# Three edits around the projections of a two-layer encoder: stores left running, a copy in place of products, clearings shared out

## What was changed

1. **Setup's stores.** SP no longer waits for the three stores at the end of the setup block. The waits move to where the data is next needed: before the loads of `mkT` and `mv` at the end of each projection, and into the block for uneven positions, which this input doesn't enter. The order of the stores is now memory layer 0, bias, memory layer 1. `kv_sb` and `ext_sb` get addresses above everything that the projection writes (`below_stores`). Among the loads the first memory weights go ahead of the positions, and `rel_sb` ahead of `x`.
2. **Straddling values.** The projection no longer makes `va_mid`. At the start of attention SP copies it out of `va` in two DMAs from SBUF to SBUF, 64 partitions and 192 KB each; PE waits for both before the first use.
3. **Seam.** 61 semaphores that are no longer used after the merge are cleared by SP near the end of its list in layer 0's retrieval. The 32 of the retrieval are cleared at the seam, dealt out to the five engines in turn: 7, 7, 6, 6, 6.

```
+RETRIEVAL_SEMS = ("row_free", "diag_full", "chosen", "ret_chain", "gap_ready", ...)
...
-            kv_sb = tmp("kv_sb", [P, L, 2, UNIT])
...
+            tmp("below_stores", [P, 42 * 256])
+            kv_sb = tmp("kv_sb", [P, L, 2, UNIT])
             ext_sb = tmp("ext_sb", [L * BH, EXT])
...
                     sp.dma_start(mem_sb[:, :, :], mem_t).then_inc(s_mem, 16)
+                    sp.dma_start(wm[:, 0, 0], w_mem[0, :, :, 0:MH * P]).then_inc(wm_in[0][0], 16)
                     sp.dma_start(pos_b[:, :], pos_in.to_broadcast((P, T))).then_inc(s_small, 16)
-                    sp.dma_start(wm[:, 0, 0], w_mem[0, :, :, 0:MH * P]).then_inc(wm_in[0][0], 16)
+                    sp.dma_start(rel_sb[:, :], relT).then_inc(s_rel, 16)
                     sp.dma_start(x[:, :, :], x_t).then_inc(s_x, 16)
                     sp.dma_start(gb[:, :, :], ln_in[None, :, :].to_broadcast((P, 2, D))).then_inc(s_gb, 16)
-                    sp.dma_start(rel_sb[:, :], relT).then_inc(s_rel, 16)
...
-                    sp.wait_ge(ext_done, 2)
-                    sp.dma_start(bias_d[0].rearrange("b (r e) -> b r e", r=P),
-                                 ext_sb[:, :].unsqueeze(1).to_broadcast((L * BH, P, EXT))).then_inc(s_ext, 16)
                     for l in range(L):
                         sp.wait_ge(kv_taken, KV_JOBS * (l + 1))
                         sp.dma_start(kv_d[l], kv_sb[:, l]).then_inc(kv_stored, 16)
+                        if l == 0:
+                            sp.wait_ge(ext_done, 2)
+                            sp.dma_start(bias_d[0].rearrange("b (r e) -> b r e", r=P),
+                                         ext_sb[:, :].unsqueeze(1).to_broadcast((L * BH, P, EXT))).then_inc(s_ext, 16)
                     sp.wait_ge(s_small, 48)
-                    sp.wait_ge(s_ext, 16)
-                    sp.wait_ge(kv_stored, 16 * L)
...
+            before = [s for name, s in layer_sems.items() if name not in RETRIEVAL_SEMS] if layer < L - 1 else []
...
             if layer < L - 1:
-                for s in layer_sems.values():
-                    nc.gpsimd.sem_clear(s)
+                engines = (nc.gpsimd, nc.vector, nc.scalar, nc.tensor, nc.sync)
+                for n, name in enumerate(RETRIEVAL_SEMS):
+                    engines[n % len(engines)].sem_clear(layer_sems[name])
                 nc.all_engine_barrier()
...
-        outs += [(va_mid[:, w, :], VA_W, NT + w) for w in range(NT - 1)]
...
                 ring.load_all(sp, lambda u: w_proj[layer, u], N_UNITS)
+
+                sp.wait_ge(kv_stored, 16 * L)
+                sp.wait_ge(rows_stored, 16)
                 sp.dma_start(mkT[:, :, :].rearrange("p h m -> p (h m)"), kv_d[layer, :, 0, :]).then_inc(kv_in, 16)
...
-                starts = [t * P for t in range(NT)] + [CHUNK + w * P for w in range(NT - 1)]
+                starts = [t * P for t in range(NT)]
...
             @block.sync
             def _(sp):
+
+                sp.dma_start(va_mid[0:CHUNK, :, :], va[CHUNK:P, 0:NT - 1, :]).then_inc(mid_in, 16)
+                sp.dma_start(va_mid[CHUNK:P, :, :], va[0:CHUNK, 1:NT, :]).then_inc(mid_in, 16)
                 for t in range(NT):
...
                     if kind == "A":
+                        if t == 1 and g == 0:
+                            pe.wait_ge(mid_in, 32)
...
                 sp.dma_start(gb[:, :, :], ln2[layer][None, :, :].to_broadcast((P, 2, D))).then_inc(gb_in, 16)
+
+                for done in settled:
+                    sp.sem_clear(done)
```

More of the change, by code:

```diff
@@ L53 @@
 SLOTS = 12
+RETRIEVAL_SEMS = ("row_free", "diag_full", "chosen", "ret_chain", "gap_ready", "gate_exp", "z_ready", "th_ready", "w_ready",
+                  "acc_free", "var2_ready", "rstd2_ready", "gb2_in", "wq_full0", "wq_full1", "wq1_full", "q_full0", "q_full1",
+                  "q_in_sbuf0", "q_in_sbuf1", "s_full0", "s_full1", "s_out0", "s_out1", "ln1_scaled", "ln1_gained",
+                  "x1_ready", "xT_turned", "xT_copied", "o_out", "ln1_done", "rstd1_done")
 OUT_ORDER = [(t, h) for t in range(NT) for h in range(2)]
@@ L347, in build @@
         with nc.If(is_uneven > 0):
-            any_positions_bias(nc, sem, pos_in, pos_cols, relT, bias_d)
+            any_positions_bias(nc, sem, s_ext, pos_in, pos_cols, relT, bias_d)
         row_in = [sem(f"row_in{r}") for r in range(SLOTS)]
@@ L366, in build @@
                     mv = att("mv", [P, MEM // P, MH * P])
-                    project(nc, layer, layer_sem, banks, y_hi, y_lo, kv_d, swap_halves, cosT, sinT,
+                    project(nc, layer, layer_sem, kv_stored, s_ext, banks, y_hi, y_lo, kv_d, swap_halves, cosT, sinT,
                             w_proj, projT, va, va_mid, vb, mkT, mv, ring, turn_and_split, unit_products)
@@ L374, in build @@
                       ring, turn_and_split, unit_products)
+            before = [s for name, s in layer_sems.items() if name not in RETRIEVAL_SEMS] if layer < L - 1 else []
             with ExitStack() as retrieval:
                 xT = retrieval.enter_context(nc.sbuf_tensor(f"xT{layer}", [P, DC, T], F32))
-                retrieve(nc, layer, layer_sem, row_in, psum, banks, x, xT, gb1, moments1, rstd1, stats1, var_eps1, stats_of, w_q, ident, alpha_ident, iota16, table_base,
+                retrieve(nc, layer, layer_sem, before, row_in, psum, banks, x, xT, gb1, moments1, rstd1, stats1, var_eps1, stats_of, w_q, ident, alpha_ident, iota16, table_base,
                          minus_half, uv_rows, ln2)
             if layer < L - 1:
-                for s in layer_sems.values():
-                    nc.gpsimd.sem_clear(s)
+                engines = (nc.gpsimd, nc.vector, nc.scalar, nc.tensor, nc.sync)
+                for n, name in enumerate(RETRIEVAL_SEMS):
+                    engines[n % len(engines)].sem_clear(layer_sems[name])
                 nc.all_engine_barrier()
@@ L390, in _, with any_positions_bias @@
                 sp.wait_ge(stored, 16)
-def any_positions_bias(nc, sem, pos_in, pos_cols, relT, bias_d):
+def any_positions_bias(nc, sem, rows_stored, pos_in, pos_cols, relT, bias_d):
     NR = 2 * CLIP + 1
@@ L550, in part, with project @@
         return self.hi[:, s, lo:hi], self.lo[:, s, lo:hi]
-def project(nc, layer, layer_sem, banks, y_hi, y_lo, kv_d, swap_halves, cosT, sinT,
+def project(nc, layer, layer_sem, kv_stored, rows_stored, banks, y_hi, y_lo, kv_d, swap_halves, cosT, sinT,
             w_proj, projT, va, va_mid, vb, mkT, mv, ring, turn_and_split, unit_products):
@@ L746, in attend @@
         turned, turned_out = layer_sem("probs_turned"), layer_sem("probsT_ready")
+        mid_in = layer_sem("va_mid_in")
         y_full, y_out = layer_sem("y_full"), layer_sem("y_out")
@@ L1117, in _, with retrieve @@
                 nc.gpsimd.tensor_tensor(rstd1[:, 0:1], var_eps1[:, 0:1], minus_half[:, :], ALU.pow).then_inc(rstd_done, 1)
-def retrieve(nc, layer, layer_sem, row_in, psum, banks, x, xT, gb1, moments1, rstd1, stats1, var_eps1, stats_of, w_q, ident, alpha_ident, iota16, table_base,
+def retrieve(nc, layer, layer_sem, settled, row_in, psum, banks, x, xT, gb1, moments1, rstd1, stats1, var_eps1, stats_of, w_q, ident, alpha_ident, iota16, table_base,
              minus_half, uv_rows, ln2):
```

## The computation

```
h = layer_norm(x)
for each of 2 layers:
    qa, ka, va, qb, kb, vb, qm, gate_pre = split(h @ w_in)
    ya = sliding-window attention, own and previous chunk of 64 frames, learned sinks
    yb = attention over own and 8 previous chunks, with a clipped relative-position bias
    mk, mv = split(mem @ w_mem_kv);  ym = cross-attention of qm into 256 memory tokens
    merged = sigmoid(gates) * (ya @ w_a, yb @ w_b, ym @ w_m), summed
    h = layer_norm(alpha * h + merged @ w_out)
    h = layer_norm(alpha * h + retrieval(h))   # 8 heads x 16 experts for each frame, gathered rows
```

## Where the time went without the edit

| what | value |
|---|---|
| device time, three runs | 4088.2, 4094.86, 4093.04 us; median 4093.04 us |
| the profiled execution's own time | 4081.67 us |
| its span in the profile | 4079.9 us, 37783 instructions |
| busy share: PE, DVE, POOL, ACT | 85%, 62%, 42%, 21% |
| mean granted TensorE clock | 0.944 of full speed |
| gathers (software queue) | 1073.81 MB, 63.8% of 16 DMA engines' span |
| all other DMAs (SP's queue) | 142.42 MB, 10.9% |

### One profiled run, no edit

How to read it: one execution, slowest core, us unless ns; L and a number is a source line. 1 busy time by engine, 2 the same in 40 slices (tenths; PEclk the granted TensorE clock), 3 DMA queues, 4 the chain that set the end, 5 groups by cost and what they waited for, 6 DMA issues and landing times. The chain is left out here.

```text
span 4079.9 us, 37783 instructions
## 1 busy us (share of the span) xinstructions
PE 3454.6 (85%) x11368; PEld 1935.9 (47%) x11368; DVE 2521.3 (62%) x6616; ACT 849.3 (21%) x2383; POOL 1710.4 (42%) x1326
## 2 busy tenths in 40 slices
PE   6999999899877777777779899989997778787776
PEld 4776787444433333333348768864443333333332
DVE  3317332777777777787631563256778777777774
ACT  1225322111111111111112443211111111111111
POOL 0333343444444544444424234444444444544452
PEclk8999999999989989999989999989999998999998
DMA  8221222899999999999922202249999999999996
GB/s 204 87 78 37 78 93 100 330 406 408 421 421 422 421 413 421 415 407 421 421 102 93 68 30 95 93 189 395 407 415 421 421 421 416 422 417 419 408 418 289
DMA packets 193476, 1218.16 MB, mean 299 GB/s; under 512 B 20496, under 2 KB 26656, under 8 KB 61344
## 3 DMA queue, kind: packets, MB, share of 16 engines
q0 software_dynamic: 147456, 1073.81, 63.8%
q1 hardware_dynamic: 45856, 142.42, 10.9%
HBM read 1206.71 MB, written 9.44 MB: 298 GB/s over the span
## 5 line engine op out<-in xcount | busy, mean ns | idle before, releaser
L1234 POOL DMA_INDIRECT uv_ring<-uv_tab,idx_all x1024 | 1218.9, 1190 | 1413.0 <-PE psum L1520 1307.2
L1350 DVE CUSTOM_DVE_ANT_0 uv_ring<-uv_ring,x 128x1024 f32<-128x1024 f32 x1024 | 1235.1, 1223 | 581.7 <-DMA uv_ring<-uv_tab,idx_all 580.9
L1519 PE MATMUL psum<-uv_ring,diag 128*128 128x512 f32 x2048 | 1144.4, 642 | 459.0 <-ACT diag L1481 458.9
L1520 PE MATMUL psum<-uv_ring,diag 128*128 128x512 f32 x2048 | 1108.7, 624 | 0.0
L1519 PEld LDWEIGHTS psum<-uv_ring,diag 128*128 128x128 f32 x2048 | 395.6, 203 | 1034.8 <-ACT diag L1481 627.9
L1520 PEld LDWEIGHTS psum<-uv_ring,diag 128*128 128x128 f32 x2048 | 413.4, 202 | 537.0 <-issue 537.0
L1481 ACT ACTIVATE diag<-ident,weight 128x128 f32<-128x128 f32 x1024 | 340.9, 392 | 509.1 <-PE psum L1520 255.5
L1473 ACT ACTIVATE th<-z_in 128x4 f32<-128x4 f32 x256 | 52.2, 204 | 1550.0 <-DVE z_in L1355 1550.0
L537 POOL TENSOR_TENSOR w_lo<-raw_mw,w_hi 128x1024 fp32r<-128x1024 f32 x96 | 229.7, 2392 | 319.9 <-POOLq L536 319.9
L1499 PE MATMUL psum<-xT,wq 128*128 128x512 f32 (+2 forms) x576 | 250.6, 554 | 13.6 <-DMA wq<-w_q 10.3
L537 POOL TENSOR_TENSOR y_lo<-raw_w,y_hi 128x1024 fp32r<-128x1024 f32 x56 | 136.3, 2435 | 250.7 <-POOLq L536 250.7
(11 more groups left out here) (210 smaller groups left out, 3831.5 us busy)
## 6 DMA issues: line engine op xcount, KB each, us to landing
raw_mw<-w_merge SPq DMA_DIRECT2D x96, 512.0 KB, 3.4
raw_w<-w_proj SPq DMA_DIRECT2D x56, 512.0 KB, 3.4
wq<-w_q SPq DMA_DIRECT2D x36, 576.0 KB, 8.0
uv_ring<-uv_tab,idx_all POOLq DMA_INDIRECT x1024, 16.9
wm<-w_mem SPq DMA_DIRECT2D x4, 2048.0 KB, 21.5
bias_rows<-ext_sb SPq DMA_DIRECT2D x1, 5120.0 KB, 54.5
bias_odd<-bias_rows SPq DMA_DIRECT2D x2, 2048.0 KB, 8.1
bias_even<-bias_rows SPq DMA_DIRECT2D x2, 1536.0 KB, 6.9
```

Of the source, the lines that this page charges most:

```text
L1234: nc.gpsimd.indirect_dma_start(ring[:, slot, :], None, uv_rows, bass.IndirectOffsetOnAxis(ap=idx_all[:, unit, k:k + 1], axis=0)).then_inc( ...
L1350: done = mark(nc.vector.tensor_tensor_reduce(u, u, tokens, 1.0, 0.0, ALU.mult, ALU.add, z[:, g % 2, k:k + 1]))
L1519: pe.matmul(acc(tile, 0), d, v[:, 0:512], start=False, stop=last)
L1520: pe.matmul(acc(tile, 1), d, v[:, 512:1024], start=False, stop=last).then_inc(row_free, 1)
```

## On the chip

New time over old: 0.9943, so faster.

The changed kernel takes 4065.94 us (median of 5 runs, 4061.62 to 4073.36); the kernel before, with five runs by then, 4088.43 (4084.96 to 4094.86). The ratio is 0.9943, with a 95% interval of 0.9928 to 0.9957: 22.5 us faster by the medians. The profiled execution took 4061.62 us, its span is 4059.7, 20.2 under the span before. One execution of the stores alone (experiment 1) took 17383 us and is left out of its ratio.

A forecast was written before the change was run, and what follows sets the result against it. Each block ends at a barrier of all engines, held by SP's in-order store queue, PE's gapless products or POOL's clearings. Terms -0.9, -17.3 and -6.3 sum to -24.5 us: 4068.5 on the median, range 4060 to 4078.

The forecast's parts named there:

- Straddling values: Projection, both layers: 72 products fewer for each layer at 0.12 us, -17.3 us in all.
- Seam: Between the layers: the longest list of clearings falls from 92 to 7, -6.3 us.
- Stores left running: End of setup: barrier 24.8 us earlier, but unit 0 waits behind the bias store; net -0.9 us, bounds -3 and +1.6.
- the order: SP's queue at setup's end: transfers move one after the other, so weight unit 0 waits behind the bias store.
- the arithmetic of the landing: SP's queue: bias store lands at 98.35, second memory store at 100.8, unit 0 at 102.0; gain 1.4 us.
- The half clock: Projection's start, layer 0: after idling some 25 us PE begins products at half clock, costing 0.5 us more.
- Signs: Profile marks named ahead, such as setup's barrier at 72 to 74 and first product at 105 to 108.
- Weights pass the store: Projection's start: unit 0 not held behind the bias store, products 24.8 us earlier; -48.4 us, 4044.6; chance 0.07.
- SP is held at its issue: Setup's end: second memory store's issue held, SP late to the barrier; sum -20.6 us, 4072.4; chance 0.08.
- The copies hold attention up: Attention's start: slow copies delay bias loads and PE's va_mid wait; slower than before, 4139 at 40 us each; chance 0.03.
- The values aren't PE's to save: Projection's end: mv or POOL ends the block, leaving a few microseconds of -17.3; sum near -10, 4083; chance 0.04.

The follow-up runs named there:

- the stores alone: The kernel before with only the first edit (setup's stores left running, new order of loads and stores): 4090.27 us, ratio 1.0000.
- experiment 1: Three kernels, each the kernel before with one of the three edits: stores 4090.27 us, copy 4071.72 us, clearings 4084.81 us.
- the copy alone: The kernel before with only the second edit (straddling values copied by DMA): 4071.72 us, ratio 0.9962.
- the clearings alone: The kernel before with only the third edit (semaphore clearings spread over engines and retrieval): 4084.81 us, ratio 0.9986.
- experiment 5: Changed kernel plus unread PE products before layer 0's first product: 50 behind the wait for x's split, 4078.14 us; 100 ahead of it, 4067.85 us.
- the pieces: Changed kernel with the bias store cut into 16 pieces behind the loads of layer 0's units 2 to 17: 4039.97 us, ratio 0.9875.

## Looking back

### Why the prediction held in the sum, and which term missed

**The sum.** Forecast 24.5 us off the profiled execution, 4068.5 on the median; measured 20.1 by the profiles and 22.5 by the medians, 4065.94. The time lies in the range, but the term of the stores came out with the other sign. That 4068.5 lies as near as 2.6 us is partly luck: it was set on a median of three runs, 4093.04, and with five runs that median is 4088.43, 4.6 lower, while the saving came out 2.0 smaller than forecast.

**Straddling values: as forecast.** -17.3 was summed from 72 products of 0.12 us for each layer. The changed kernel shows 8.56 in layer 0, and the copy alone 7.9 and 8.5 by stage. PE's last product and its eviction still end the block: mv landed 5.2 us after its issue at 267.95, at 273.2, and the last product ends at 274.9. The copies were priced between nothing and 3.9 us under cover; they land in 3.0 and cost nothing.

**Seam: as forecast.** -6.3 forecast, 6.06 between DVE and PE, 6.0 by stage with the clearings alone. The 0.2 is PE's list: its six clearings lie about 0.12 us apart where POOL's lie 0.07, so PE is last.

**Stores left running: the term that missed.** Forecast -0.9, between -3 and +1.6. At the first value product it is +2.06 in the changed kernel (263.25 against 261.19) and +0.31 with the stores alone. The step that held is the order: the second memory store's issue wasn't held (0.31 us instead of 14.58), the barrier came at 72.0, and unit 0 still waited for the bias store. What failed is the arithmetic of the landing, in three small pieces. The first memory store was issued at 41.86 instead of 41.4, the bias store at 42.23, and it landed 57.5 us later, at 99.7 instead of 98.35. The second memory store and unit 0 took 4.7 us behind it where 3.65 were put: 104.4 instead of 102.0. ACT's rounding at 104.47 is then 1.1 later than before, not 1.4 earlier. The half clock took 0.9 more than before (154.47 against 153.53), where 0.5 was put. Of these the store's own lateness doesn't return: in the three other kernels with this queue (the stores alone and both of experiment 5) it lands 56.3 us after its issue, at 97.3 to 98.4. The piece that returns is the transfers behind it: 4.6 to 5.0 us to ACT's rounding in all four. Nothing here points to a mechanism that the forecast left out; it took a difference of 1.4 us between two sums of 60 us. ACT's start with unit 0 scatters from 102.1 to 104.5 over the four kernels, and the term is nothing within 2 us.

**Signs.** Of those named ahead, the barrier (72.0), the 96 products, the 8.6 us, the seven clearings and the 5.53 us at the seam came. The store's landing (57.5 for 54 to 57), unit 0's (29.5 for some 27) and the first product (108.78 for 105 to 108, at clock 0.50) lie just outside, all on the late side and for the reason above; "at clock 0.50" came.

**The rivals.** *Weights pass the store* is out: unit 0 didn't pass. But its price was near: once the order is turned round by hand, in the pieces, the first product comes 27.2 us earlier than before, where that rival had 24.8. That the whole is then 48.5 us faster than before, against its 48.4, is partly luck: in the profiles the stages with an edit give 52.1 us, and longer attentions take 9 of them back. The rule that the prediction set against its rows, issue a DMA early and wait late (the Trainium skill, page "DMA: Bandwidth & Descriptors", section "Rules for kernel authors"), gives nothing here by itself, 1.0000 with the stores alone, because the next load stands behind the store in the same queue. *SP is held at its issue* is out by the 0.31 us. It showed up in a harmless place: of the issues of units 0 and 1 together 5.07 us, one was held 4.69. *The copies hold attention up* is out by 3.0 us and by 318.61. *The values aren't PE's to save* is out by the 8.56 us.

### What to carry to other kernels

A barrier that waits for a store can be dropped without any gain, when the next load is issued on the queue in which the store still runs: look for the first transfer that somebody needs, and for what stands ahead of it. A long store with a late reader belongs in pieces behind the loads that are urgent, each piece small enough for the slack of one step (here 320 KB behind each 512 KB load; other sizes weren't run); here that was worth 26 us, more than the whole change. Products saved on an engine that ran without a gap up to a barrier came out as counted here, 8.6 us for 72, and clearings in a list that all engines wait for were worth spreading, 6.0 us.

### What the runs showed that was not expected

- Another engine's queue was no full way round: with the bias store on ScalarE's queue, SP's second memory store and unit 0 stood still for 14.5 us, and then shared the engines with it.
- After 23 us of products at full clock, 4.11 us of idling were followed by products at 0.50; after 2.76 us of idling behind the turning of `x`, in the kernel with the pieces, they ran at 1.00 from the first. How long PE idled doesn't decide it alone: in the kernel before, 1.99 us were followed by three products 0.24 to 0.30 us apart and then, from 108.49 to 111.5, by products 0.43 apart, where the full clock makes one every 0.23. What decides stays open here.
- Spacing of one engine's semaphore clearings: some 0.12 us on PE and 0.08 on DVE, 0.07 on POOL and 0.05 on SP, whose 61 run from 1049.7 to 1053.0.
